# The opening of a decoder layer on eight cores: latent and C's key products first, k by k as x arrives, and the own-row chunks behind them

## The chip, the cores and the metric

One Trainium2 chip, a program on its 8 cores. Each core computes 128 of the 1024 output rows by itself; nothing is exchanged. The time is the device time of the slowest core, in microseconds. The engines are TensorE (PE, with its weight loads as PEld), VectorE (DVE), ScalarE (ACT), GpSimd (POOL) and SyncE (SP), which issues most transfers.

## The reference

One layer of depth 1, sequence 1024, width 1024, all in fp32. Cut to what matters here:

```python
h = rms_norm(x, ln_mix_g)
proj = h @ w_in          # qa ka va | cq ckv kpe | qc kc vc | ga gb gc
ya = diff_attention(qa, ka, va, ...)            # branch A: 4 heads, two maps each, relative bias
yb = mla_attention(cq, ckv, kpe, ...)           # branch B: 8 heads over a latent of 128 + 32 rope
yc = swa_sink_attention(qc, kc, vc, ...)        # branch C: 8 heads on 2 key heads, window of 128
merged = sigmoid(ga)*(ya@p_a) + sigmoid(gb)*(yb@p_b) + sigmoid(gc)*(yc@p_c)
x = x + merged @ w_o
x = x + conv_ffn(rms_norm(x, ln_ffn_g), w_up, conv_w, conv_b, w_down)
```

`ckv` (128 columns) and `kpe` (32) of all tokens are the latent of B, both with an rms norm; `kc` and `vc` are 128 columns each.

## The kernel before

**Layout.** A core holds x turned, eight chunks k of 128 features by 1024 tokens, with its own 128 rows and 2 more (the halo of the convolution) as the last 130 tokens (`OWN`). `h_own` holds these 130 times the gain of the norm. The factor 1/rms of the norm is applied later, to what was projected, so products need not wait for the sums of squares.

**Own-row chunks.** `whole(kind, i, h_own)` is one 128-column piece of a projection for the 130 own rows: eight k, each an fp32 product that the chip runs as two instructions of 130 columns. qc, qa, cq and the gates ga, gb, gc are such chunks. `chunk_out` on DVE copies a result out of PSUM; there are two slots for them, so chunk c waits till c-2 is out. `gate(n)` is one gate's chunk, on PE and on DVE.

**Token products.** Keys, values and the latent of all tokens are computed as tokens by columns (`tokens`), with three products (`mm3`) of halves in a reduced fp32 form for each k: high by high, high by low, low by high. `hT2` holds x's high half (ACT, `high`) and low half (DVE, `h_low`); weights are split likewise (`split` on ACT into `w_hi`; `low` on DVE or POOL into `w_lo`), in three buffers each. A unit of 512 KB is one piece of the weight stream in `PLAN`; SP loads units in that order into four slots of `raw`, each load waiting until the slot's last unit is used, and six early ones into `lent`, the place of the split buffers.

**Order of work.** There is no scheduler: each engine's program is written out, and semaphores with counts tie them. PE first runs the chunks qc 0 to 3 and seven gates with four rounds of `square_sums` (the squares of x, added over features by a product with ones) between them as x arrives. DVE takes the token sums out of PSUM by eight products with the identity, and only then PE begins `tokens` for C's keys and values (its PSUM place was that of the sums). Then come the chunks of qa and cq, norms, C's scores and values with gates between their steps, B's queries, and the keys of A (`ka`, four half blocks of 96 products, 128 x 256), the latent (`lat`, two half blocks of 96 products, 128 x 160), the values of A (`va`, four half blocks). `key_flips` turns normalised keys in PE; `key_out` brings them to SBUF, half on ACT, half on DVE; `value_out` likewise for values. `halves` are the four PSUM pieces of 1024 columns; keys use 2, 3, 0, 1, the latent 2 and 3, values 0, 1, 2, 3. On ACT, the issue of four kinds of transfers for attention A (mask, h_bias, band_a, h_band) stands between the last `key_out` and the first `value_out`. `mirrored` turns the relative bias of C with a product, and DVE's `biases` adds the mask to it.

**Behind.** Attention A, then B in two halves (`attend`), then the projection of B, w_o, and the FFN. At the end of B, ACT loads the own rows of x into `x2` again (L1409), and DVE adds them to each w_o chunk (L2108). After 8 heads of B are done (`x_uv`), SP may also fill 22 further slots with FFN weights.

## Time and profile before

| | |
|---|---|
| median of 3 runs | 551.92 us (549.14 to 553.93) |
| the profiled execution | 557.03 us; span of its slowest core, 555.1 us |
| spans of the 8 cores | 533.7 to 555.1 us |
| PE busy | 494.7 us, 89% of the span |
| DVE / ACT / POOL busy | 54% / 32% / 7% |
| HBM read | 79.85 MB, 145 GB/s over the span |

The profile is one execution, shown for the slowest core. Matmuls are pipelined and their ends are modelled, so rates are read from starts: from one row to a later one, divided by the instructions between. The granted clock (PEclk) is a share of full speed, 2.4 GHz; in a single stretch it is 1 or one half (1.2 GHz). What ended an engine's idle time is inferred from semaphores.

### The profile page before, as it was taken

The numbers are of one execution on the slowest core, as the hardware profiler recorded it, in microseconds if no ns is written. First come the engines' busy times: TensorE is split into PE (matmuls) and PEld (weight loads), VectorE is DVE, ScalarE is ACT, GpSimd is POOL, SyncE is SP. The second block draws the span as 40 slices with busy tenths as digits, with TensorE's granted clock in tenths as the row PEclk, the third lists the DMA queues.
The fourth block names the chain that finished last, engine by engine and source line by source line (L and its number), as shares of the span: only waits on it lengthen the run. The fifth ranks groups of instructions, "written<-read, shape, count | busy, mean of one in ns | idle before, by whom it ended". The sixth has DMA issues, their size and how long they took to land.

```text
span 555.1 us, 9005 instructions; the slowest of 8 cores (533.7 to 555.1 us)
## 1 busy us (share of the span) xinstructions
PE 494.7 (89%) x3618; PEld 444.4 (80%) x3618; DVE 300.6 (54%) x733; ACT 177.2 (32%) x328; POOL 36.8 (7%) x39
## 2 busy tenths in 40 slices
PE   2867796799899889999999988988996899999997
PEld 1755686599899789999965774966886899999995
DVE  1635538743594574471127787975331456555655
ACT  0344203231341312122015454522400344454443
POOL 0300000000300402030130100000000000000000
PEclk9879799999899899999996799999898999999999
DMA  8998414436702601060110010008269999999201
GB/s 206 298 282 249 156 39 147 145 128 213 233 29 70 207 2 58 20 183 13 39 40 0 2 39 0 1 2 270 109 174 305 339 342 324 321 342 371 101 1 39
DMA packets 25413, 81.01 MB, mean 146 GB/s; under 512 B 2908, under 2 KB 6424, under 8 KB 24856
## 3 DMA queue, kind: packets, MB, share of 16 engines
q1 hardware_dynamic: 21920, 75.84, 41.9%
q10 hardware_dynamic: 2920, 3.50, 2.6%
q0 software_dynamic: 528, 1.07, 1.1%
q8 instruction: 29, 0.48, 0.4%
q14 instruction: 16, 0.13, 0.1%
HBM read 79.85 MB, written 0.54 MB: 145 GB/s over the span
## 4 chain that ended last, share of the span: by engine, by line
PE 68%; DVE 12%; DMA 9%; SPq 5%; ACT 3%; issue 2%; POOL 1%; DVEq 0%; ACTq 0%
PE ps L559 64%; PE ps L568 4%; DMA lent<-in_units 4%; DMA x<-in_xT 4%; DMA raw<-in_units 2%; SPq L421 1%; SPq L438 1%; DVE ps L1996 1%; SPq L430 1%; POOL w_lo L398 1%; ACT probs_c L1148 1%; SPq L433 1%; DVE att L1732 0%; DVE bias_a L1942 0%; DVE ps L2029 0%
## 5 line engine op out<-in xcount | busy, mean ns | idle before, releaser
L559 PE MATMUL ps<-w_hi,hT 128*128 128x256 f32 (+1 forms) x688 | 128.0, 288 | 8.2 <-DVE rs L1648 3.9
L559 PEld LDWEIGHTS ps<-w_hi,hT 128*128 128x128 f32 x688 | 110.3, 197 | 9.0 <-DVE rs L1648 4.1
L559 PE MATMUL ps<-w_lo,hT 128*128 128x256 f32 (+1 forms) x344 | 98.6, 287 | 0.0
L559 PEld LDWEIGHTS ps<-h_own,raw 128*128 128x128 f32 x448 | 56.1, 204 | 15.4 <-issue 10.2
L559 PE MATMUL ps<-h_own,raw 128*128 128x130 f32 x448 | 58.3, 291 | 11.2 <-DVE h_own L1563 6.0
L559 PEld LDWEIGHTS ps<-w_lo,hT 128*128 128x128 f32 x344 | 67.6, 197 | 0.0
L559 PEld LDWEIGHTS ps<-hf,raw_y 128*128 128x128 f32 x432 | 49.8, 190 | 2.3 <-issue 1.5
L559 PE MATMUL ps<-hf,raw_y 128*128 128x130 f32 x432 | 50.0, 275 | 1.4 <-DVE hf L2117 1.4
L398 POOL TENSOR_TENSOR w_lo<-raw,w_hi 128x1024 fp32r<-128x1024 f32 (+1 forms) x10 | 22.5, 2268 | 221.9 <-ACT w_hi L1065 221.9
L559 PE MATMUL ps<-w_hi,aT 128*128 128x512 f32 x88 | 32.3, 413 | 0.4 <-DVE w_lo L398 0.4
L1328 ACT ACTIVATE probs<-ps,att 128x1024 f32<-128x1024 f32 x16 | 17.8, 1114 | 20.5 <-DVE att L1998 18.2
L1426 ACT ACTIVATE ff_c<-ps,small 128x128 f32<-128x128 f32 x44 | 19.8, 451 | 14.2 <-PE ps L559 12.2
L559 PEld LDWEIGHTS ps<-hf,raw_x 128*128 128x128 f32 x192 | 22.5, 190 | 0.5
L559 PE MATMUL ps<-hf,raw_x 128*128 128x130 f32 x192 | 22.6, 274 | 0.0
L559 PEld LDWEIGHTS ps<-h_own,lent 128*128 128x128 f32 x96 | 13.7, 228 | 10.6 <-issue 10.6
L1065 ACT ACTIVATE w_hi<-raw 128x1024 fp32r<-128x1024 f32 (+1 forms) x15 | 15.0, 1011 | 21.1 <-DMA raw<-in_units 17.8
L559 PE MATMUL ps<-h_own,lent 128*128 128x130 f32 x96 | 14.0, 314 | 8.5 <-DMA lent<-in_units 8.5
L398 DVE TENSOR_TENSOR w_lo<-raw_y,w_hi 128x1024 fp32r<-128x1024 f32 x10 | 12.2, 1224 | 17.0 <-ACT w_hi L1065 17.0
L1209 ACT ACTIVATE k_sq<-ps 128x1024 f32<-128x1024 f32 (+1 forms) x6 | 5.5, 918 | 46.5 <-PE ps L559 46.5
L1831 DVE TENSOR_SCALAR va<-ps,r_col 128x256 f32<-128x256 f32 x8 | 3.4, 462 | 31.0 <-PE ps L559 31.0
L559 PEld LDWEIGHTS ps<-w_hi,aT 128*128 128x128 f32 x88 | 16.5, 188 | 4.1 <-issue 0.9
L559 PE MATMUL ps<-w_lo,aT 128*128 128x512 f32 x44 | 17.4, 395 | 0.0
(332 smaller groups left out, 815.8 us busy)
## 6 DMA issues: line engine op xcount, KB each, us to landing
raw<-in_units SPq DMA_DIRECT2D x58, 512.0 KB, 4.9
raw_y<-in_units SPq DMA_DIRECT2D x39, 512.0 KB, 16.1
raw_x<-in_units SPq DMA_DIRECT2D x21, 512.0 KB, 17.5
lent<-in_units SPq DMA_DIRECT2D x12, 512.0 KB, 15.4
xs<-in_xT SPq DMA_DIRECT2D x4, 1024.0 KB, 24.1
wide<-tvec POOLq DMA_DIRECT2D x1, 1024.0 KB, 14.6
h_bias<-in_h_mask ACTq DMA_DIRECT2D x2, 512.0 KB
raw<-in_units SPq DMA_DIRECT2D x2, 384.0 KB, 3.9
```

The source lines that it names most:

```text
L398: which.tensor_tensor(lo_of(u)[:, 0:n], raw_of(u)[:, 0:n], hi_of(u)[:, 0:n].bitcast(F32), ALU.subtract)\
L421: sp.dma_start(raw_of(u)[:, 0:n], t["units"][u][:, 0:n]).then_inc(raw_loaded[RAW_SLOT[u]], 16)
L430: sp.dma_start(xs[:, 2 * q:2 * q + 2, :], t["xT"][:, 2 * q:2 * q + 2, :]).then_inc(s(f"x_in{q}"), 16)
L433: sp.dma_start(pos_near, bass.AP(t["pos_row"].tensor, S - 3 * P, [[0, P], [1, 3 * P]]))\
L438: sp.dma_start(pat_h[32 * h:32 * h + rows, at:at + m], t["const"][rows * h:rows * (h + 1), CONST[col][0]:CONST[col][0] + m])\
L559: return pe.matmul(o, a, b, start=start, stop=stop, skip_group_check=True)
L568: return pe.transpose(dst, src, cn("ident"))
L1065: A.activation(hi_of(u)[:, 0:n], raw_of(u)[:, 0:n], ACT.Copy).then_inc(s("unit_hi"), 1)
L1148: A.activation(probs_c[:, hh, :], halves[1][:, hh * 256:(hh + 1) * 256], ACT.Exp, bias=att[:, 16 * Q + hh:16 * Q + hh + 1], accum_out=att[ ...
L1328: A.activation(probs[:, slot, :], ps[0][:, slot * S:(slot + 1) * S], ACT.Exp, bias=att[:, 8 * m + n:8 * m + n + 1], accum_out=att[:, 8 * m ...
L1426: A.activation(ff_c[:, j % 4, part, :], chunk_slot("up", part * FF + j)[:, HALO:T], ACT.Identity, scale=conv(part, 2, j), bias=conv(part, ...
L1996: step(V.tensor_tensor_reduce(out=sc, in0=sc, in1=bias_of(n), scale=1.0, scalar=-3.0e38, op0=ALU.add, op1=ALU.max, accum_out=top))
```

## The change

The latent products and C's keys and values are taken k pair by k pair at the very beginning (`first_pair`), into PSUM banks that stay open over all eight k; x's chunks are loaded one by one between the four weight units that these need, ahead of the own rows. The own-row chunks qc, qa and one gate follow, and five gates are moved behind C's first scores. The sums of x's squares become columns: eight products with one column of ones, and one for the own rows; DVE reads them directly. The latent is normalised, turned and scaled right behind. The `lat` blocks between the keys and values of A are gone; values use PSUM pieces 2, 3, 2, 3. ACT issues the second load of the own rows in attention B's second half, into `x_own`, the place of branch A's gate.

```diff
-PLAN = ([("qc", c, UNIT) for c in range(4)] + units_of(GATES[:GATES_1]) + [("qa", 0, UNIT)] + [("kvc", q, UNIT) for q in range(2)]
-        + [("qa", c, UNIT) for c in range(1, 4)] + [("cq", c, UNIT) for c in range(2)] + units_of(GATES[GATES_1:GATES_2]) + [("uq", 0, 8 * B_QD)] + units_of(GATES[GATES_2:])
+PLAN = ([u for q in range(2) for u in (("lat", q, 4 * LAT), ("kvc", q, UNIT))]
+        + [("qc", c, UNIT) for c in range(4)] + [("qa", c, UNIT) for c in range(4)] + units_of(GATES[:GATES_1])
+        + [("cq", c, UNIT) for c in range(2)] + units_of(GATES[GATES_1:GATES_2]) + [("uq", 0, 8 * B_QD)] + units_of(GATES[GATES_2:])
         + [("ka", g, UNIT) for g in range(2)] + [("uq", 1, 8 * B_QD)] + [("pc", p, UNIT) for p in range(4)]
-        + [("ka", g, UNIT) for g in range(2, 4)] + [("lat", q, 4 * LAT) for q in range(2)]
+        + [("ka", g, UNIT) for g in range(2, 4)]
         + [("va", g, UNIT) for g in range(4)]
...
-N_FIRST = 10
+N_FIRST = 14
 LENT = 2 * SPLIT
 U_MORE = UNIT_OF["wo", LENT]
-LENT_TO = {**{RAW + i: i for i in range(LENT)}, **{UNIT_OF["wo", i]: i for i in range(LENT)}}
-X_AFTER = {1: 0, 3: 1, 5: 2, 7: 3}
+LENT_TO = {**{N_FIRST - LENT + i: i for i in range(LENT)}, **{UNIT_OF["wo", i]: i for i in range(LENT)}}
+OPENING = 4
...
-LOW_ON_POOL = {u: PLAN[u][0] in ("ka", "lat", "va") for u in SPLIT_UNITS}
+LOW_ON_POOL = {u: PLAN[u][0] in ("ka", "va") for u in SPLIT_UNITS}
...
-CHUNKS = ([("qc", c) for c in range(4)] + GATES[:GATES_1] + [("qa", c) for c in range(4)] + [("cq", c) for c in range(2)]
+CHUNKS = ([("qc", c) for c in range(4)] + [("qa", c) for c in range(4)] + GATES[:GATES_1] + [("cq", c) for c in range(2)]
...
+        lat_raw = [ps[1][:, S:S + 3 * LAT], ps[1][:, S + 512:S + 512 + 3 * LAT], ps[0][:, S:S + 2 * LAT]]
+        x_sums, x_own_sums, n_odd = ps[0][:, S + 512:S + 512 + TT], ps[0][:, S + 544:S + 544 + T], ps[0][:, S + 700:S + 701]
...
-        K_AT = (2, 3, 0, 1)
+        K_AT, V_AT = (2, 3, 0, 1), (2, 3, 2, 3)
...
-                    if u >= N_FIRST:
-                        sp.wait_ge(s("unit_used"), UNIT_OF["va", 3] + 1)
+                    sp.wait_ge(s("unit_used"), OPENING if u < N_FIRST else UNIT_OF["va", 3] + 1)
...
+                if u < OPENING:
+                    for k in (2 * u, 2 * u + 1):
+                        sp.dma_start(xs[:, k, :], t["xT"][:, k, :]).then_inc(s("x_first") if k == 0 else s(f"x_in{u}"), 16)
                 if u == 0:
+                    sp.dma_start(const[:], t["const"]).then_inc(s("const_in"), 16)
+                if u == OPENING - 1:
                     for i in range(2):
                         c = slice(4 * i, 4 * i + 4)
-                        sp.dma_start(h_own[:, c], t["xT"][:, c, OWN]).then_inc(s(f"own_in{i}"), 16)
-                if u == 1:
-                    sp.dma_start(const[:], t["const"]).then_inc(s("const_in"), 16)
-                if u in X_AFTER:
-                    q = X_AFTER[u]
-                    sp.dma_start(xs[:, 2 * q:2 * q + 2, :], t["xT"][:, 2 * q:2 * q + 2, :]).then_inc(s(f"x_in{q}"), 16)
-                if u == max(X_AFTER):
+                        sp.dma_start(h_own[:, c], t["xT"][:, c, OWN]).then_inc(s("own_in"), 16)
...
+            def first_pair(kind, pair):
+
+                u = UNIT_OF[kind, pair // 2]
+                n = {"lat": LAT, "kvc": 256}[kind]
+                if kind == "lat":
+                    places = [(tt, lat_raw[tt // 3][:, tt % 3 * LAT:tt % 3 * LAT + LAT], tt % 3 == 0) for tt in range(TT)]
+                else:
+                    places = [(5 + b, halves[2][:, b * 256:(b + 1) * 256], b % 2 == 0) for b in range(3)]
+                wait_split(pe, u)
+                for kk in (2 * pair, 2 * pair + 1):
+                    pe.wait_ge(s("h_lo"), kk + 1)
+                    w = [x[:, kk % 4 * n:kk % 4 * n + n] for x in (hi_of(u), lo_of(u))]
+                    for tt, o, opens in places:
+                        ins = mm3(o, [hidden(kk, a, tt) for a in range(2)], w, kk == 0 and opens, kk == KC - 1)
+                if pair % 2:
+                    ins.then_inc(s("unit_used"), 1)
...
-                for half in range(2):
-                    c = slice(half * 512, half * 512 + 512)
-                    ins = mm(ps[1][:, c], cn("ones"), xs[:, 2 * pair, c], pair == 0, pair == 3)
+                if pair == 0:
+                    pe.wait_ge(s("tvec_copied"), 1)
+                for tt in range(TT):
+                    mm(x_sums[:, tt:tt + 1], xs[:, 2 * pair, tt * P:(tt + 1) * P], cn("ones")[:, 0:1], pair == 0 and tt == 0,
+                       pair == 3)
+                ins = mm(x_own_sums, cn("ones"), xs[:, 2 * pair, OWN], False, pair == 3)
...
+            first_pair("lat", 0)
+            first_pair("kvc", 0)
+            pe.wait_ge(s("const_in"), 16)
+            square_sums(0)
+            pe.wait_ge(s("chk_ready"), 1)
+            mm(n_odd, cn("ones"), chk[:, 4, 0:1], False, True)
+            first_pair("lat", 1)
+            first_pair("kvc", 1)
+            square_sums(1)
+            first_pair("lat", 2)
+            first_pair("kvc", 2)
+            square_sums(2)
+            square_sums(3)
+            first_pair("lat", 3)
+            first_pair("kvc", 3)
...
-            pe.wait_ge(s("x_ss_read"), 1)
-            tokens([UNIT_OF["kvc", 0], UNIT_OF["kvc", 1]], halves[2], 256, (5, 6, 7), 4, hidden)
-            mirrored(0)
+            pe.wait_ge(s("l_nk"), 1)
+            for tt in range(TT):
+                ins = flip(ps[1][:, S + tt * P:S + (tt + 1) * P], lat_tok[:, tt, :])
+            ins.then_inc(s("l_T"), 1)
             whole("qa", 1, h_own)
             norm_sums(NORM_QC, rs[:, 1, :], 4, cn("blk64"))
+            pe.wait_ge(s("l_out"), 1)
+            mirrored(0)
+            whole("qa", 2, h_own)
             mirrored(1)
-            whole("qa", 2, h_own)
             whole("qa", 3, h_own)
+            gate(0)
...
-            keyed(lat_u, 0, 2, LAT, LAT)
+            keyed(va_u[0:2], 0, V_AT[0])
             key_flips(2)
             keys_out(2)
-            keyed(lat_u, 1, 3, LAT, LAT)
+            keyed(va_u[0:2], 1, V_AT[1])
             key_flips(3)
-            keys_out(3)
-            keyed(va_u[0:2], 0, 0)
-            latent_flips(0)
-            latent_flips(1)
             keys_out(4)
-            keyed(va_u[0:2], 1, 1)
-            pe.wait_ge(s("l_out"), 1)
-            keyed(va_u[2:4], 0, 2)
-            pe.wait_ge(s("l_out"), 2)
-            keyed(va_u[2:4], 1, 3)
+            values_out(1)
+            keyed(va_u[2:4], 0, V_AT[2])
+            values_out(2)
+            keyed(va_u[2:4], 1, V_AT[3])
...
+            for pair, unit in enumerate((("kvc", 0), ("lat", 1), None, ("kvc", 1))):
+                if pair == 0:
+                    split("lat", 0)
                 high(2 * pair)
                 high(2 * pair + 1)
+                if unit:
+                    split(*unit)
                 squares(pair)
...
-            split("lat", 0)
             key_square(2)
             key_out(0)
             key_square(3)
-            split("lat", 1)
             split("va", 0)
             key_out(1)
-            key_square(4)
+            split("va", 1)
             key_out(2)
-            key_square(5)
-            split("va", 1)
             split("va", 2)
...
+                if half == 1:
+                    act.wait_ge(s("merged"), 1)
+                    act.dma_start(x_own, t["xT"][:, :, OWN]).then_inc(s("x_again"), 16)
...
-            act.wait_ge(s("x_uv"), B_HEADS)
-            act.dma_start(x2[:], t["xT"][:, :, OWN]).then_inc(s("x_again"), 16)
...
+            for pair, unit in enumerate((("kvc", 0), ("lat", 1), None, ("kvc", 1))):
+                if pair == 0:
+                    low(dve, UNIT_OF["lat", 0])
                 h_low(2 * pair)
                 h_low(2 * pair + 1)
-                gate(2 * pair - 2)
+                if unit:
+                    low(dve, UNIT_OF[unit])
                 square_pair(pair)
-                gate(2 * pair - 1)
-            gate(6)
-            low(dve, UNIT_OF["kvc", 0])
...
+            V.tensor_scalar(a[:, 0:TT], x_sums, 1.0 / D, EPS, ALU.mult, ALU.add)
+            rsqrt(V.tensor_scalar(a[:, TT:n], x_own_sums, 1.0 / D, EPS, ALU.mult, ALU.add), a, y, h)
...
+            dve.wait_ge(s("l_sq"), 1)
+            sq3 = lat_sq.rearrange("p (t n) -> p t n", t=TT)
+            a, it, y, h = (stat[:, m, 0:2 * TT] for m in range(4))
+            step(V.tensor_reduce(a[:, 0:TT], sq3[:, :, 0:P], AX.X, ALU.add))
+            step(V.tensor_reduce(a[:, TT:], sq3[:, :, P:LAT], AX.X, ALU.add))
+            for i, inv in enumerate((1.0 / P, 1.0 / B_ROPE)):
+                v = a[:, i * TT:(i + 1) * TT]
+                step(V.scalar_tensor_tensor(v, v, inv, eps_col[:], ALU.mult, ALU.add))
+            rsqrt_any(a, it, y, h)
+            chunk_out("qc", 0, qc[:, 0, :])
+            for i, o in enumerate(lat_raw):
+                blocks, n = slice(3 * i, min(3 * i + 3, TT)), (3, 3, 2)[i]
+                raw_l = o.rearrange("p (t n) -> p t n", t=n)
+                V.tensor_tensor(kpe[:, blocks], raw_l[:, :, P:LAT], over(y[:, TT + 3 * i:TT + 3 * i + n], [P, n, B_ROPE]), ALU.mult)
+                ins = V.tensor_tensor(lat_tok[:, blocks, :], raw_l[:, :, 0:P], over(y[:, 3 * i:3 * i + n], [P, n, P]), ALU.mult)
+                if i == 0:
+                    chunk_out("qc", 1, qc[:, 1, :])
+            ins.then_inc(s("l_nk"), 1)
+            chunk_out("qc", 2, qc[:, 2, :])
 
             def pack(dst, src, e, tau, count, stride, rows):
...
-            norm(NORM_QC, qc, [sm("g_cq")] * 4, inv=1.0 / C_HD, lacking=True, between=(lambda: chunk_out("qa", 3, qa[:, 3, :]),))
+            chunk_out("qa", 1, qa[:, 1, :])
+            norm(NORM_QC, qc, [sm("g_cq")] * 4, inv=1.0 / C_HD, lacking=True, between=(lambda: chunk_out("qa", 2, qa[:, 2, :]),))
+            dve.wait_ge(s("c_band_in"), 16 * (1 + C_HEADS))
+            dve.wait_ge(s("c_late_in"), 16 * (2 + 12))
+            biases(0)
+            biases(1)
+            chunk_out("qa", 3, qa[:, 3, :])
+            gate(0)
             for e in range(2):
                 for tau in range(2):
...
-                chunk_by("wo", c, x2[:, c, :], x2[:, c, :], ALU.add)
+                chunk_by("wo", c, x2[:, c, :], x_own[:, c, :], ALU.add)
```

On PE, from its first instruction, a row is an instruction's output and inputs with its shape and the semaphores it waits for (`h_own`: own rows; `lent`, `raw`: weights). Before:

```order
L559 MATMUL ps<-sig,small 12x384 [waits pos_in,small_in]
L559 MATMUL ps<-h_own,raw 128x130 [waits own_h,raw_loaded0]
L559 MATMUL ps<-h_own,raw 128x130 x3
L559 MATMUL ps<-h_own,raw 128x130 [waits own_h]
...
L559 MATMUL ps<-xs,const 128x512 [waits x_sq_pair]
L559 MATMUL ps<-xs,const 128x512
L559 MATMUL ps<-h_own,lent 128x130 [waits raw_loaded20,ch_evac]
...
L559 MATMUL ps<-w_hi,hT 128x256 [waits low_dve,x_ss_read]
```

The same engine and place in the changed kernel (`w_hi,hT` and `w_lo,hT`: token products, 160 columns for the latent and 256 for C):

```order
L561 MATMUL ps<-sig,small 12x384 [waits pos_in,small_in]
L561 MATMUL ps<-w_hi,hT 128x160 [waits h_lo,low_dve]
L561 MATMUL ps<-w_lo,hT 128x160
L561 MATMUL ps<-w_hi,hT 128x160 x2
...
L561 MATMUL ps<-w_hi,hT 128x160 [waits h_lo]
...
L561 MATMUL ps<-w_hi,hT 128x256 [waits h_lo,low_dve]
...
L561 MATMUL ps<-const,xs 128x1 [waits tvec_copied,x_sq_pair,const_in]
L561 MATMUL ps<-const,xs 128x1 x7
L561 MATMUL ps<-xs,const 128x130
```

The token products now stand first and wait for each chunk's low half (`h_lo`), no longer for the sums.

On ACT, between the keys and the values of A (`k_sq`: squares of keys or of the latent, `ka`: key_out, `va`: value_out, `w_hi`: a weight split). Before:

```order
L1209 ACTIVATE k_sq<-ps 128x1024 [waits k_sq_read,unit_used]
L1065 ACTIVATE w_hi<-raw 128x640 [waits unit_used,raw_loaded1]
L1065 ACTIVATE w_hi<-raw 128x1024 [waits unit_used,raw_loaded2]
L1216 ACTIVATE ka<-ps,small 128x512 [waits a_kT]
L1209 ACTIVATE k_sq<-ps 128x640 [waits k_sq_read,kv_first]
...
L1272 DMA mask<-in_mask 128x1024 [waits ch_evac]
...
L1278 DMA h_band<-tvec 32x1x128 x4
L1226 ACTIVATE va<-ps,r_col 128x256 [waits kv_first]
```

And in the changed kernel:

```order
L1244 ACTIVATE k_sq<-ps 128x1024 [waits k_sq_read,unit_used]
L1089 ACTIVATE w_hi<-raw 128x1024 [waits unit_used,raw_loaded2]
L1250 ACTIVATE ka<-ps,small 128x512 [waits a_kT]
L1089 ACTIVATE w_hi<-raw 128x1024 [waits unit_used,raw_loaded3]
...
L1295 DMA mask<-in_mask 128x1024 [waits ch_evac]
...
L1301 DMA h_band<-tvec 32x1x128 x4
L1258 ACTIVATE va<-ps,r_col 128x256 [waits kv_first]
```

The first split behind the last key square is now that of va 0, whose products come next on PE; before, it was one of the latent, with that of va 0 behind it. The order of the transfers and value_out is the same as it was.

## Rows read from the trace of the kernel before

**Rows 1.** The cores: span and mean granted clock.

```profile
core 3: 555.1 us, clock 0.947
core 4: 533.7 us, clock 0.974
```

**Rows 2.** Windows: length, busy of PE, PEld, DVE, ACT, POOL, clock, DMA share, GB/s.

```profile
0.00:64.40 64.40, 39.07 (x212) 32.35 (x212) 29.24 (x73) 20.60 (x19) 5.35 (x13) 0.91 0.83 239
...
100.00:120.00 20.00, 16.32 (x136) 14.76 (x137) 13.11 (x35) 7.70 (x31) 0.00 (x0) 1.00 0.42 132
```

**Rows 3.** Timeline of ACT: start, length, work [idle before, and what ended it].

```profile
19.48 2.19 ACT L1102 ACTIVATE hT<-xs,small 128x1024 fp32r<-128x1024 f32 x2 [17.01 <-DMA xs<-in_xT]
...
45.62 2.19 ACT L1102 ACTIVATE hT<-xs,small 128x1024 fp32r<-128x1024 f32 x2 [1.59 <-DMA xs<-in_xT]
```

**Rows 4.** Timeline of PE in the opening: chunks, token products, mirrored band.

```profile
33.65 6.45 PE L559 MATMUL ps<-h_own,lent 128*128 128x130 f32 x32 [4.62 <-DMA lent<-in_units]
...
41.65 3.75 PE L559 MATMUL ps<-h_own,lent 128*128 128x130 f32 x32
...
64.41 0.58 PE L559 MATMUL ps<-w_hi,hT 128*128 128x256 f32 x1 [3.93 <-DVE rs L1648]
...
75.43 1.88 PE L559 MATMUL ps<-wide,const 128*128 128x512 f32 x4
```

**Rows 5.** Timeline of DVE: first step of the position check, first low halves.

```profile
16.79 0.17 DVE L1587 TENSOR_SCALAR sig<-pos 128x9 int32<-128x9 int32 x1
...
22.05 2.47 DVE L1566 SCALAR_TENSOR_TENSOR hT<-xs,small,hT 128x1024 fp32r<-128x1024 f32 x2
```

**Rows 6.** Chain that ended last: latent half block, then value half block.

```profile
226.69 10.69 PE ps L559 x96
...
238.25 11.36 PE ps L559 x96
```

**Rows 7.** Timeline: norm of qc (DVE), C's first scores, B's queries (PE).

```profile
85.23 0.70 DVE L1524 SCALAR_TENSOR_TENSOR rs<-ps,eps_own 128x260 f32<-128x260 f32 x2
...
89.57 0.76 DVE L1539 SCALAR_TENSOR_TENSOR merged<-merged,small,rs 128x520 f32<-128x520 f32 x1
...
100.18 1.13 PE L559 MATMUL ps<-kc,merged 64*128 64x256 f32 x8 [0.29 <-DVE rs L1521]
...
137.37 2.44 PE L559 MATMUL ps<-lq,raw 128*96 128x130 f32 x16
```

**Rows 8.** Timeline of ACT, PE, ACT's queue and POOL between keys and values.

```profile
214.28 1.03 ACT L1209 ACTIVATE k_sq<-ps 128x1024 f32<-128x1024 f32 x1 [10.93 <-PE ps L559]
...
237.21 1.04 PE L568 MATMUL ps<-const,nk 128*128 128x128 f32 x8
...
238.30 0.36 ACTq L1272 DMA_DIRECT2D mask<-in_mask  x1
...
238.96 1.05 ACT L1065 ACTIVATE w_hi<-raw 128x1024 fp32r<-128x1024 f32 x1
...
239.15 2.40 POOL L398 TENSOR_TENSOR w_lo<-raw,w_hi 128x1024 fp32r<-128x1024 f32 x1 [19.26 <-ACT w_hi L1065]
...
240.09 2.59 ACTq L1278 DMA_DIRECT2D h_band<-tvec  x4
...
249.65 0.84 ACT L1226 ACTIVATE va<-ps,r_col 128x256 f32<-128x256 f32 x2 [9.06 <-PE ps L559]
```

**Rows 9.** The chain again: the second load of the own rows.

```profile
405.92 19.47 DMA x<-in_xT
```

**Rows 10.** By tile: w_o's and the residual's products, of core 3, then core 4.

```profile
L559 PE MATMUL ps<-merged,lent x96: 272/275/426, 413.5 to 432.8; 128*128 128x130 f32 x96
L559 PE MATMUL ps<-const,x x16: 273/275/275, 438.1 to 439.8; 128*128 128x128 f32 x16
...
L559 PE MATMUL ps<-merged,lent x96: 272/275/277, 398.5 to 411.4; 128*128 128x130 f32 x96
L559 PE MATMUL ps<-const,x x16: 273/275/275, 416.7 to 418.4; 128*128 128x128 f32 x16
```

180 lines of the change are left out of this document (63 added, 117 removed).

## The prediction

> **What bounds the kernel now.** I read the cores first [rows 1]: core 3 has the longest span, 555.1 us, core 4 the shortest, 533.7, at almost the same granted clock, so the slowest core is late by waits, not by work. The sum below is core 3's. The profiled execution took 557.0 us, 1.9 more than that span and 5.1 more than the median of the three runs, 551.9; I work out a difference and take it off the median.
>
> Then the stretch before the token products [rows 2]: in 64.4 us TensorE is busy for 39.1, at a granted clock of 0.91. ScalarE's rows say what the start waits for [rows 3]: the first megabyte of x is there at 19.48 us, the fourth at 45.62. PE meanwhile works through own-row chunks as weights land, at two speeds: 32 instructions of 130 columns took 6.45 us after a pause, at the low clock (0.20 each), and 3.75 later (0.117) [rows 4]. Its first token product starts only at 64.41, after 3.93 us of waiting for DVE's sums of x, and the 72 of them fill the time to 75.43 [rows 4]: 11.0 us, where 72 at the later rate (96 in 11.36 us, 0.118 each [rows 6]) are 8.5. **A pause of 3.9 us so costs another 2.5 at 1.2 GHz behind it.** From the token products on, PE is nearly the only bound: latent blocks (96 of 160 columns, 10.69 us) and key and value blocks (11.36) follow each other without idle time [rows 6]. The last long wait is for the second load of the own rows of x: 19.47 us of it stand in core 3's chain [rows 9].
>
> **The opening.** PE's queue now begins with pair 0 of the latent products, which needs the low half of x chunk 0. On DVE, that lies behind the position check, which took from 16.79 to 22.05 [rows 5] (5.3 us; it waited behind the first own-row chunk then, waits only for small inputs now and starts at about 7), the low half of the first latent weights (0.7 us as 640/1024 of a 1024-column one) and h_low itself (1.24, half of the 2.47 in [rows 5]): 14.0 us. For the arrival of chunk 0 I estimate 10 us from the bytes ahead of it; a lower end is 8, the upper the 19.48 of [rows 3], with which PE would begin at 23. Nearest is the low end, since half a megabyte is wanted and most of what was queued ahead is moved behind.
>
> A pair of k is 48 latent products at 10.69/96 = 0.111 (5.35 us), 18 of C's keys and values at 0.118 (2.1 us) and the sums of x. These are of a shape that the trace lacks: nine 4-byte products, each two instructions, eight of them with one column. I price all 18 at a chunk's 0.114 to 0.117, 2.1 us; the bounds are 1.7 (if the one-column ones cost three quarters of that) and 3.6 (0.20, the slow rate of [rows 4]). The old sums of a pair took about as long, so this edit is worth nothing either way. One pair: 9.5 us at full clock; the first is taken 2.3 us longer, since PE comes out of a pause. Pair 0 ends at 25.8, pair 3 at 54.3. Its data come in time if x's last chunks land by about 36 us; 7.5 MB are queued ahead of them and not 10.5 MB as for the 45.62 of [rows 3], and at that same rate this is 34. The thinnest place is the third kvc pair, which needs the low half of the second kvc weights, and DVE makes that behind chunk 7.
>
> Own-row chunks follow. Four qc and qa 0 at 1.83 each, the latent transposes (0.9), qa 1, the norm sums of qc (0.5), the first mirrored band (1.9) and qa 2 lead to 70.9, with half a microsecond of waiting for DVE, which has the latent norm (some 4 us of short steps) ahead of its first copies out. **A new wait stands there**: the second mirrored band needs biases(0), and DVE now does that behind the norm of qc. In the old run this norm took from 85.23 to 90.33 [rows 7], 5.1 us, plus 1.2 for the bias; with DVE beginning it at 67.3 and one copy between, PE stands from 70.9 to 75.5 (4.6 us, and 1.5 at low clock behind). Then band, qa 3, gate 0, transposes, cq twice, gates 1 and 2: C's first scores come at **93 instead of 100.18** [rows 7], though they now have the latent products (21.4 us) behind them and five gates fewer (9.2 us).
>
> The five gates now lie between these scores and the latent queries (137.37 before [rows 7]). PE idled there for 3.7 us from 100 to 120 [rows 2], in the small waits of C's softmax, and 0.6 outside; going through the chain again with one or two gates more in each gap, 2.4 remain. 93 + 37.2 + 9.2 - 1.9 = 137.5. **At that point nothing is gained or lost**; all of the gain is the latent work that no longer comes later: 2 x 10.7 us and the 0.9 of transposes, **-22.3 us**. The rows of core 4 would reach this point later than before, since its x came sooner: the opening mainly brings the late cores to the early ones.
>
> **Two waits take the latent blocks' place.** First, ScalarE splits va 0 behind key_square(3), the square of the keys' last half block. Before, that weight was split while latent products ran. Now PE wants it as soon as it has transposed (0.9 us). From rows of that stretch [rows 8]: square 1.03, split 1.05, POOL's low half 2.40, 0.3 between them, is 4.8 us after the keys' end: **3.9 idle and 2.5 at low clock**, as before the first token product [rows 4]. Second, PE's third value block reuses the PSUM half of the first and so waits for value_out(0). On ScalarE this stands behind key_out(3) and the issue of mask, h_bias, band_a and four h_band transfers. Those issues began 0.05 us after the last key transposes and held ScalarE's queue from 238.30 to 242.68 [rows 8]; nobody waited, as value_out(0) was due at 249.65. Now PE waits: 4.5 and the two copies of 0.84 make **5.4 idle and 2.5 at low clock**. DVE's half of value_out(0) lies behind a key_out and eight short steps on kpe and is ready at about 4.1 by my estimate, so ScalarE's is the later. Together **+14.3 us**. Bounds of each low-clock part: 0 (if the rate does not fall) and 3.
>
> **The own rows in B.** The load that took 19.47 us beside the burst of FFN weights [rows 9] is issued some 20 us earlier, ahead of that burst, and has till the first w_o chunk, some 30 us. Its issue holds ScalarE's queue for about as long as mask's, 0.36 [rows 8], while ScalarE waits for DVE's next maxima; I take nothing for it, and 0.7 at most if it delays that exponential. Its price in PE time is read between cores: from the first w_o product to the residual's transposes core 3 needs 24.6 us, core 4 18.2, with the same instructions [rows 10]. **-6.4 us** on core 3, at most 7 (core 4 still waits a little); on a core like core 4 near 0.5. The FFN behind is PE's own time and moves with it.
>
> **Sum**: 0 - 22.3 + 14.3 - 6.4 = -14.4 us; 555.1 becomes 540.7, the profiled execution 542.6, and the median 551.9 - 14.4 = **537.5 us**.
>
> **A rule that speaks against it.** The k-by-k order makes PE wait for x in the middle of its products. [Rows 4] show what such pauses cost, 0.20 instead of 0.117 us each for 6.45 us. The Trainium skill ("TensorE: Matmul & The Clock Gate", section "Loop structure matters more than you think") names a loop that waits for a DMA before each k's matmuls as the bad one, because TensorE turns cold. That page would have the whole opening at half rate, which is rival C.
>
> **Rivals.**
> A, 0.62: as above, 537.5; its own range 531 to 544.
> B, 0.14: one or both of the new value-stage waits is not there, or costs no clock. For it: ScalarE's queue may get the issues out faster when DMA is idle. Against: the order of ScalarE's instructions leaves no way around. Without both, 523; without the clock part, 532.5.
> D, 0.16: the opening is held by x after all. [...] If the last x lands at 41 to 45.6, PE loses 3 to 9 us: 541 to 547.
> C, 0.08, the slower side: PE outruns x in every pair and pauses each time. Its place is the wait for h_lo in pairs 1 to 3. All 264 products then run at the low clock: 4 x (48 x 0.09 + 18 x 0.095) = 24 us, of which 2.3 is counted, +21.6: 559. It decides from the point where x's chunks come further apart than PE needs, 9.5 us per pair; in the old run a megabyte came each 7.7 us, which speaks against it.
> That the products aren't moved at all is excluded by the instruction order.
>
> **Range and chances.** A and most of D and B: 525 to 547. About 1% is what a measurement of this kernel can tell from no change, so faster means below 546.4 and slower above 557.4: A, B and most of D are faster, 0.85; the end of D and a mild C, 0.09; C, 0.06.
>
> **What would show it.** PE's first 160-column product near 14 us, pair 3's end near 54; x's last chunk by 36; C's first scores near 93 and the latent queries near 137; an idle stretch of some 4 us before the first value block that ends on POOL's w_lo, and one of some 5 us before the third that ends on ScalarE's va; no DVE wait for x before the w_o chunks, and 18 us between them and the transposes. It is wrong if the first value block starts right behind the transposes (B), if PE's waits for h_lo sum to over 3 us (D), or if the clock stays low beyond the first pair (C).

## The result: 1.2% slower

Against 553.9 us for the kernel before the changed kernel takes 569.9 us (median of 10 runs each). The comparison takes only runs in which no die ran at a lower clock than the other, while the medians contain others, and the times and ratios below are of such runs where nothing else is said: the ratio is **1.0119, 95% interval 1.0067 to 1.017**. Timed again on another chip, it took 557.6 and 558.7 us against 551.0 to 552.8. Forecast were 537.5 us and a range of 525 to 547: the prediction was wrong.

The page of the slowest core, core 5: its span, busy time of each engine, and PE's busy share and granted clock in 40 slices of the span, in tenths.

```profile
span 552.5 us, 9093 instructions; the slowest of 8 cores (542.2 to 552.5 us)
...
PE 502.1 (91%) x3674; PEld 456.2 (83%) x3674; DVE 292.8 (53%) x706; ACT 177.1 (32%) x328; POOL 33.1 (6%) x37
...
PE   1999996999979988798698998989899899999997
...
PEclk9969597999999999989799599799899999999999
```

PE is busy for 7.4 us more than on core 3 before (494.7). Each slice is 13.8 us. Third and fifth read 6 and 5 tenths of the clock where PE's share is 9: PE works there without a pause, but slower.

**The stages.** Of the profiled executions, core 3 before [rows 1] and core 5 after have these starts, read from the first instruction of each kind (us):

| | before, core 3 | forecast | after, core 5 | after, all cores |
|---|---|---|---|---|
| first token product | 64.4 | 14 | 13.7 | 12.8 to 14.1 |
| token products of the opening end | 75.6 | 54.3 | 70.1 | 63.4 to 72.7 |
| C's first scores (halo) | 98.0 | | 108.1 | |
| C's first scores | 100.2 | 93 | 110.0 | 103.3 to 112.8 |
| B's queries | 137.4 | 137.5 | 154.5 | 147.1 to 157.9 |
| values of A end | 284.6 | 276.7 | 291.2 | 283.0 to 291.4 |
| first w_o product | 413.5 | | 419.1 | 408.6 to 419.1 |
| residual's products | 438.1 | | 435.5 | 425.0 to 435.5 |

From core 3 to core 5 that is +17.1 us up to B's queries, -10.5 from there to the end of the values (forecast -8.0: less 22.3, more 14.3), -1.0 through the attentions and -8.2 at w_o (forecast -6.4): -2.6, the difference of the spans. Core 3 before was itself slow from B's queries to the end of the values: in the medians of the eight cores that stretch went from 144.5 to 136.4 us, -8.1, which is the forecast. So all that was lost was lost ahead of B's queries. The profiled execution, 554.3 us, was shorter than each of the ten; what the spread of the opening between cores does to the others is told below.

**The opening.** PE's instructions on core 5, from the timeline (start, length of the row, operation, tiles, count); the token products start 0.11 us apart at full clock and 0.21 at half:

```profile
13.66 0.47 PE L561 MATMUL ps<-w_hi,hT 128*128 128x160 f32 x1 [6.75 <-DVE hT L1582]
...
24.26 0.41 PE L561 MATMUL ps<-w_lo,hT 128*128 128x256 f32 x1
...
27.88 1.88 PE L561 MATMUL ps<-const,xs 128*128 128x1 f32 x16
29.63 0.47 PE L561 MATMUL ps<-xs,const 128*128 128x130 f32 x2
29.93 0.28 PE L561 MATMUL ps<-sig,const 128*128 128x1 f32 x2
30.07 0.33 PE L561 MATMUL ps<-w_hi,hT 128*128 128x160 f32 x1
...
31.35 0.58 PE L561 MATMUL ps<-w_hi,hT 128*128 128x160 f32 x2
...
41.62 0.40 PE L561 MATMUL ps<-w_hi,hT 128*128 128x256 f32 x2
...
51.96 1.84 PE L561 MATMUL ps<-const,xs 128*128 128x1 f32 x16
53.66 0.47 PE L561 MATMUL ps<-xs,const 128*128 128x130 f32 x2
53.97 2.22 PE L561 MATMUL ps<-const,xs 128*128 128x1 f32 x16
...
56.97 0.63 PE L561 MATMUL ps<-w_hi,hT 128*128 128x160 f32 x2
...
68.97 0.28 PE L561 MATMUL ps<-w_lo,hT 128*128 128x256 f32 x1
```

There is no wait after 13.66: x is always there in time. The first 48 latent products take some 10.4 us (0.22 each), full rate comes only at the end of the pair. Sixteen one-column instructions follow (the sums of squares); 1.3 us behind them the products fall to half rate from 31.35 to 41.62. After the next sixteen, at 42.46, nothing falls. Within the thirty-two at 51.96 to 56.04 the clock falls at 55.3, and half rate holds until 68.97. The granted clock of the same core says it too (stretch, length, PE busy, granted clock, DMA share, GB/s):

```profile
31.20:41.60 10.40, 10.40 (x51) 0.51 0.74 235
41.60:56.50 14.90, 14.90 (x130) 0.96 0.10 36
56.50:69.00 12.50, 12.50 (x61) 0.50 0.00 1
```

On core 3 the clock fell once, within the thirty-two (half rate from 49.4 to 63.1 us), and the opening ended at 64.2; on core 0 it fell behind the sums of pairs 0, 1 and 3, and the opening ended at 72.7. In the six traces whose opening has these sums in this form (this one, and after again, early bias, value waits, own late and own again below), the clock fell within or behind the thirty-two on all 48 cores, and behind a run of sixteen on some of them only.

**The waits that were forecast.** PE's waits before the second mirrored band, the first value block, the third, as its timeline and the chain that ended last (start, length) have them:

```profile
90.84 3.75 PE L561 MATMUL ps<-wide,const 128*128 128x512 f32 x4 [4.73 <-DVE bias_c L1643]
```

```profile
230.01 1.06 ACT w_hi L1089
...
231.24 2.35 POOL w_lo L402
...
233.72 14.22 PE ps L561 x96
...
261.48 0.74 ACTq L1296
...
262.26 0.58 ACTq L1298
...
265.52 0.13 ACT va L1258
...
266.65 13.35 PE ps L561 x97
```

4.73 us for the bias (forecast 4.6), 3.79 for POOL's low half of va 0 (3.9), 5.62 for ScalarE's va behind its DMA issues (5.4). The blocks behind take 14.22 and 13.35 where a value block took 11.36 [rows 6]: 2.9 and 2.0 us of low clock (2.5 each were forecast). The products of w_o and the residual's lie 16.4 us apart now, on core 5 as on all others [rows 10]:

```profile
L561 PE MATMUL ps<-merged,lent x96: 272/275/277, 419.1 to 430.1; 128*128 128x130 f32 x96
L561 PE MATMUL ps<-const,x x16: 273/275/275, 435.5 to 437.2; 128*128 128x128 f32 x16
```

### The profile page after: what moved, and what is told of

Read it like the earlier page. It is cut to its first block, busy times and chain, and to the rows that moved or that the text cites. A ratio compares the mean times of both kernels' runs of the same rounds, so it can differ in the third digit from the quotient of the medians.

```text
span 552.5 us, 9093 instructions; the slowest of 8 cores (542.2 to 552.5 us)
## 1 busy us (share of the span) xinstructions
PE 502.1 (91%) x3674; PEld 456.2 (83%) x3674; DVE 292.8 (53%) x706; ACT 177.1 (32%) x328; POOL 33.1 (6%) x37
## 4 chain that ended last, share of the span: by engine, by line
PE 78%; DVE 12%; DMA 3%; ACT 2%; issue 2%; POOL 1%; ACTq 1%; SPq 0%; DVEq 0%; POOLq 0%
PE ps L561 75%; PE ps L570 3%; DMA raw<-in_units 2%; DVE ps L2004 2%; POOL w_lo L402 1%; DMA pos<-in_pos 1%; DVE ps L2037 1%; ACT w_hi L1089 1%; ACTq L1301 0%; DVE bias_a L1950 0%; DVE kb L1929 0%; DVE w_lo L402 0%; DVE probs L2026 0%; ACT probs L1348 0%; DVE merged L2166 0%
## 5 line engine op out<-in xcount | busy, mean ns | idle before, releaser
L561 PE MATMUL ps<-w_hi,hT 128*128 128x256 f32 (+1 forms) x688 | 144.3, 310 | 21.4 <-POOL w_lo L402 7.5
L561 PEld LDWEIGHTS ps<-w_hi,hT 128*128 128x128 f32 x688 | 123.5, 219 | 23.7 <-issue 21.9
L561 PE MATMUL ps<-w_lo,hT 128*128 128x256 f32 (+1 forms) x344 | 106.0, 308 | 0.0
L561 PEld LDWEIGHTS ps<-w_lo,hT 128*128 128x128 f32 x344 | 75.3, 219 | 0.0
L561 PE MATMUL ps<-h_own,raw 128*128 128x130 f32 x448 | 52.6, 276 | 1.9 <-DVE sig_c L1509 1.3
L561 PEld LDWEIGHTS ps<-h_own,raw 128*128 128x128 f32 x448 | 51.0, 190 | 2.9 <-DVE sig_c L1509 1.5
L402 POOL TENSOR_TENSOR w_lo<-raw,w_hi 128x1024 fp32r<-128x1024 f32 x8 | 19.3, 2428 | 231.0 <-ACT w_hi L1089 230.9
L561 PE MATMUL ps<-kb,qb 96*128 96x512 f32 x32 | 18.0, 690 | 0.0
L561 PE MATMUL ps<-pT,lat_tok 128*128 128x130 f32 x128 | 16.0, 277 | 0.8 <-DVE y_f L2031 0.8
L561 PEld LDWEIGHTS ps<-pT,lat_tok 128*128 128x128 f32 x128 | 15.2, 193 | 1.3 <-DVE y_f L2031 1.3
```

The source lines that it names most:

```text
L402: which.tensor_tensor(lo_of(u)[:, 0:n], raw_of(u)[:, 0:n], hi_of(u)[:, 0:n].bitcast(F32), ALU.subtract)\
L561: return pe.matmul(o, a, b, start=start, stop=stop, skip_group_check=True)
```

## Experiments on the opening

**Wide sums.** The x sums write 128 equal columns into the PSUM half that is free until the first own-row chunk (which now waits until DVE has read them):

```diff
-    mm(x_sums[:, tt:tt + 1], xs[:, 2 * pair, tt * P:(tt + 1) * P], cn("ones")[:, 0:1], ...)
+    mm(x_wide[:, tt * P:(tt + 1) * P], xs[:, 2 * pair, tt * P:(tt + 1) * P], cn("ones"), ...)
```

> The changed kernel, but each product that sums x's squares gives 128 equal columns (a 128x128 piece of ones instead of one column of it) into a PSUM half that is free then; same number of products. Theory A (a run of one-column products counts as rest for the clock, though PE is busy in it): behind the first low stretch at full speed, no further fall; the opening ends near 58.5 us on every core instead of 63.4 to 72.7, because 264 token products at 0.111 to 0.118 us and 72 sum products at 0.11 are 38.4 us, and the first 62 of them at low clock add 6.5; C's first scores near 98 instead of 103 to 113; 8 to 12 us off the slowest core. Theory B (the clock falls from the load as a whole, or from the start out of rest): the stretches at 0.21 us each stay, and so does the time, within 3 us.

The opening ended at 57.3 to 58.8 us on the eight cores, C's first scores came at 97.7 to 99.5. On core 5 the granted clock stayed at 1.00 to the end of the opening:

```profile
27.00:58.50 31.50, 31.50 (x281) 1.00 0.41 130
```

The instructions did not get dearer: sixteen of 128 columns take 1.78 us, sixteen of one column 1.70. Spans 536.7 to 541.6; two runs took 543.4 and 544.6 us, the kernel before beside them 549.7 to 554.2. Theory A holds, B falls. All six traces with wide sums, latent products first and no whole-array products ahead of them (below) agree: on their 48 cores the opening ended at 56.6 to 59.4 us, and once up the clock did not fall in it.

> The kernel with wide sums once more, timed, for its ratio to the kernel before. If the one-column sums alone put the change on the slow side: clearly faster than before, ratio 0.98 to 0.99, where the change itself gave 1.012.

The forecast ratio was not met: the five runs took 561.3 to 563.3 us, against 549.7 to 550.9 for the kernel before. In each of them some cores ran about 20 us longer than in the first timing. The trace has that time behind the opening: cores 0 and 1 took 141.7 us from the last value product to w_o where the others took 125.0 to 128.0, and cores 2 and 3 took 135.7 us and more from the residual's products to the end where the others took 117.0, at a granted clock of 0.91 over the span. The opening repeats the first timing's: it ends at 57.0 to 58.9 on all cores, and cores 4 to 7 span 536.0 to 544.0 at 0.95 to 0.97. So what the wide sums are worth in time rests on the first timing and on the small products' 0.9876 below.

**Spread sums.** The one-column products stay, but each stands alone, two instructions behind three token products of the next pair.

> The changed kernel, but its one-column products stand singly, one behind each three token products of the next pair, instead of in runs of 16 and 32. Theory A1 (the unbroken run is what lets the clock fall): as with the wide sums, opening ends near 58.5 us, 8 to 12 us off the slowest core. [...] Theory B (load as a whole): no change.

The opening ended at 62.3 to 69.6 us, against 63.4 to 72.7 in the change: the clock still fell on all eight cores. On core 1 the rate halves at 31.36 in the midst of the mixed stretch, and at 55.1 again. So it does not take an unbroken run, and A1 falls. In time nothing is gained: spans 543.6 to 555.8, and 557.7 and 557.8 us against 549.7 to 554.2 for the kernel before.

**One-column products elsewhere, and their control.** Sixteen products (32 instructions) are added behind the first half block of A's keys, to the kernel with wide sums, with one column and with 128.

> The kernel with wide sums plus 16 added fp32 products (32 instructions) of one column, ones by ones, into an unused place of PSUM, behind the first half block of A's keys, in a stretch that runs at full clock. Theory A (one-column products count as rest for the clock): they take some 3.4 us, and behind them the key blocks fall to 0.21 us a product on most or all cores for 7 to 12 us: from the first key product to the end of the second half block some 24.4 + 3.4 + 4 to 6 us. Theory B (the falls of the opening come from its load as a whole, or from the start out of rest): 24.4 + 3.4 us and no fall.

> The control of the run before: the same 16 added products at the same place, with 128 columns each. Theory A: 24.4 + 3.6 us from the first key product to the end of the second half block, no fall of the clock on any core. Theory B: the same as with one column.

The second half block, 96 products, took 12.8 to 13.1 us on seven cores of eight with one column (11.6 on core 1), 11.6 on all eight with 128. Core 3 with one column, then with 128 (same columns as above; the second stretch holds the added ones' end and the turned queries):

```profile
164.60:168.80 4.20, 4.20 (x40) 1.00 0.00 0
168.80:181.80 13.00, 13.00 (x99) 0.87 0.00 1
```

```profile
166.00:170.20 4.20, 4.20 (x40) 1.00 0.00 0
170.20:181.90 11.70, 11.70 (x101) 1.00 0.00 1
```

This is the cause shown away from the opening: the same engine, equally busy, with DMA at rest. The other falls near there, in the half blocks before and behind this one, all stand in or behind a wait of PE (0.8 us and more); the added products had none ahead. The forecast of 4 to 6 us was too high: some 12 to 16 products at half rate cost 1.2 to 1.5. The fall itself is the same as in the opening, its length is not: it held for 3.4 us (6.8 on core 4, where it began within the added products), there for 10.2 to 17.1. What differs is what runs behind it, 256-column products here and 160-column ones there; that this is the reason is argued from the rows, and the next two runs bear on it.

**Values first.** The wide sums, with C's 256-column products ahead of the latent ones in each pair.

> The kernel with wide sums, but in each k pair C's key and value products (256 columns, 18 of them) stand ahead of the latent products (160 columns, 48), with their weights loaded and split first. In the runs so far the first low stretch began with 48 latent products on every core and ended only 1.2 to 3.6 us after the first 256-column product, while the low stretches that began with 256-column products lasted 3.6 to 5.7 us. Theory C (160-column products hold the high clock but do not bring it back): the clock is up after some 4 to 5 us, the opening ends near 53 to 54 us instead of 58, C's first scores near 94; 4 us off the time. Rival (out of rest the clock needs its 13 us whatever runs): opening ends at 58 as before, no gain.

Core 5 leaves half rate at 18.6 us instead of 27, 5.3 us after its first product, and now within the latent products:

```profile
13.30 0.55 PE L563 MATMUL ps<-w_hi,hT 128*128 128x256 f32 x1 [7.16 <-DVE hT L1585]
...
17.62 0.63 PE L563 MATMUL ps<-w_hi,hT 128*128 128x160 f32 x2
...
18.73 0.39 PE L563 MATMUL ps<-w_hi,hT 128*128 128x160 f32 x2
```

Cores 0, 1, 3, 5 and 7 end the opening at 54.1 to 55.5, as theory C has it. Cores 2, 4 and 6 end at 59.6 to 62.0: there the second latent weights are late (DVE's w_lo), PE waits 2.2 to 3.5 us, and 1 to 2 us behind the wait the latent products run at half rate to their end:

```profile
39.92 0.34 PE L563 MATMUL ps<-w_hi,hT 128*128 128x160 f32 x1 [3.52 <-DVE w_lo L404]
...
40.88 0.62 PE L563 MATMUL ps<-w_hi,hT 128*128 128x160 f32 x2
```

No run of the kernel before took under 568.8 us beside it, so its times are not used.

**Something to do before the first product.** Five more of the very first 32x12 products; then seven whole-array ones.

> The kernel with wide sums plus five more copies of the very first product (32x12 by 384 columns, 1.4 us each at low clock) into an unused place of PSUM, right behind it, where PE waits for the low half of x chunk 0; their result is not used. If the first 13 us of token products at low clock are the price of coming out of rest alone, the first product stays at 13 to 14 us and the first low stretch shrinks by the 6 to 7 us in which PE now works: 3 us less or so (7 us at half rate); opening ends near 55 instead of 58, C's first scores near 95; 3 us off the time. Rival: the low half of x pairs 1 to 3 is now late, and nothing is gained (in the run with wide sums the low halves of pair 1 were there at 20.7 us, of pair 3 at 36.9, 8 and 13 us ahead of PE, which speaks against it); or 32x12 products do not raise the clock.

> The kernel with wide sums plus seven added fp32 products of a whole array (128x128 by 256 columns, from the small table of gains, result not used) in PE's rest ahead of the first token product. Seven at low clock are some 6 us. Theory C, with the added point that the 32x12 products of the earlier warm start used too little of the array: the clock is up before or soon after the first latent product, opening ends near 52 to 54 us instead of 58; 4 to 6 us off. Rival: as with the 32x12 products, nothing changes and the first 48 latent products stay at 0.22 us each.

The small products ran for 7.8 us, 0.65 us an instruction from the first to the last, and the latent products behind them still took 0.22 each to 23.8 us. Opening 57.2 to 58.8, as without them; ratio 0.9876 (0.9843 to 0.9908). Since the opening is that of the wide sums, this is taken as their ratio too (their own two runs, 543.4 and 544.6 against 549.7 to 554.2, give some 0.986). The whole-array ones did it on five cores of eight: opening 51.2 to 51.9. On the other three it stayed at 57.0 to 57.8. Core 0, then core 4:

```profile
6.30 6.00 PE L563 MATMUL ps<-small 128*128 128x256 f32 x14
13.12 0.31 PE L563 MATMUL ps<-w_hi,hT 128*128 128x160 f32 x1 [0.81 <-DVE hT L1588]
13.27 0.28 PE L563 MATMUL ps<-w_lo,hT 128*128 128x160 f32 x1
```

```profile
5.30 5.49 PE L563 MATMUL ps<-small 128*128 128x256 f32 x14
12.96 0.31 PE L563 MATMUL ps<-w_hi,hT 128*128 128x160 f32 x1 [2.16 <-DVE hT L1588]
...
13.22 0.62 PE L563 MATMUL ps<-w_hi,hT 128*128 128x160 f32 x2
```

Core 4 starts at full rate (0.15 and 0.11 us between starts) and falls with the third product, and then stays at half rate for the other latent products. The three cores that fell had rested 1.83, 2.16 and 3.80 us, the five that did not 0.81 to 1.32 and, one of them, 2.20. So how fast the latent products run hangs on the state in which they find the clock: they hold it and do not bring it back. The transfers are not what slows them: from 13 to 23 us the DMA share is 1.01 on core 0 and 1.04 on core 4.

## Experiments on the other terms

**Early bias.** `biases(0)` is done between the norm sums of qc and the rest of its norm.

> The changed kernel, but DVE adds biases(0) between the norm sums of qc and its root instead of behind the norm. If the wait of 4.7 us before the second mirrored band is DVE's order alone, it goes and C's first scores come 4 to 6 us earlier, 4 to 6 us off the time. Rival: DVE bounds this stretch as a whole (25 of 40 us busy, in long chains), the wait turns up before C's scores, and nothing is gained, within 1 us.

From the end of the opening to C's first scores it is 32.7 to 33.0 us now on all eight cores, where the change has 39.1 to 40.1: 7 us, the wait and its half rate. Nothing took its place. Ratio 1.0018 (0.9967 to 1.0068).

**Value waits.** On ScalarE `split("va", 0)` goes ahead of `key_out(0)`, `value_out(0)` ahead of the four kinds of DMA issues.

> The changed kernel, but ScalarE splits va 0 one place earlier, ahead of key_out(0) and the square of the last half block, and value_out(0) stands ahead of the issue of mask, h_bias, band_a and h_band. If the two waits have the causes that the prediction named: the idle 3.8 us before the first value block (on POOL's w_lo) and the 5.6 before the third (on ScalarE's va) go, and with them some 2.6 and 1.7 us at low clock; last key block to end of the values 13 us shorter, same on all cores; time 12 to 13 us less. Rival: another releaser stands right behind each (DVE's half of value_out(0), at about 4.1 us by the prediction's estimate, the raw unit's load, the far biases that then start late): 4 to 7 us less.

Less than half of it: from the start of the last key block to the end of the values it is 68.2 us in the median of the cores, where the change has 73.4. The wait ahead of the first value block is gone: key block and the first two value blocks follow each other (core 0: 213.4 to 251.0, 288 products). But part of it has moved to the front of the last key block, which waits for DVE's turned queries (`qb`) for 3.36 us on all eight cores instead of 1.56, with low clock behind. The split of va 0 comes earlier, so POOL now makes its low half at the same time as DVE writes `qb`, and that step takes 2.50 us; in the change it takes 0.69, with POOL at rest (core 3, 210.28). Core 0:

```profile
210.47 2.34 POOL L402 TENSOR_TENSOR w_lo<-raw,w_hi 128x1024 fp32r<-128x1024 f32 x1 [11.39 <-ACT w_hi L1089]
```

```profile
210.87 2.50 DVE L1823 TENSOR_TENSOR qb<-qf,rs 96x520 f32<-96x520 f32 x1
```

```profile
213.42 0.49 PE L561 MATMUL ps<-w_hi,hT 128*128 128x256 f32 x1 [3.36 <-DVE qb L1823]
```

The wait ahead of the third value block is 4.26 us instead of 5.62 and has DVE's name:

```profile
256.15 0.55 PE L561 MATMUL ps<-w_hi,hT 128*128 128x256 f32 x1 [4.26 <-DVE va L1858]
```

The rival's releaser, then: DVE's half of value_out(0) behind eight steps on kpe, due 4.1 us behind the keys by the prediction's own estimate. Ratio 1.0051 (1.0012 to 1.009), 0.7% below the change's, with intervals that overlap.

**The own rows loaded late**, as before the change:

> The changed kernel with only one part undone: the own rows of x are loaded again behind attention B, into x2, as before. If that part works as the prediction says: from the first w_o product to the residual's products 18 to 25 us on the slow cores instead of 16.4, 2 to 8 us more on them. Rival: with the opening changed the load meets no burst and takes no longer, within 1 us.

> The changed kernel with the own rows loaded late, once more, timed. By the trace of the first run of it (16.4 to 25.0 us from the first w_o product to the residual's, against 16.4 on all cores of the change): the slowest core 2 to 8 us later, ratio to the kernel before 1.015 to 1.025 where the change gave 1.012. Rival: the slowest core is set by the opening and is seldom the one that waits for this load, then within 0.3% of the change.

In the two traces the residual's products begin 16.4 to 25.7 us behind the first of w_o, on eight of the sixteen cores over 21 us; in the change 16.4 on all. Core 0 of the first run, to hold against core 5 above:

```profile
L561 PE MATMUL ps<-merged,lent x96: 272/275/426, 418.3 to 437.9; 128*128 128x130 f32 x96
```

Two runs of the second timing took 567.2 and 567.3 us, against 549.7 to 550.9 for the kernel before beside them: 1.031, above the 1.015 to 1.025 forecast, where the change, on other chips, is at 1.012. The part is worth some 10 us, and in both traces the slowest core is one that waits (23.5 and 25.1 us); the rival falls.

## Putting the parts right

> Wide sums, biases(0) early, and both value waits: va 0 split one place earlier; value_out(0) ahead of key_out(3) on ScalarE and on DVE (so ahead of the DMA issues and of DVE's eight steps on kpe), and PE asks for the last key_out only behind the third value block. Each term as the trace of its own run gives it: opening 5 to 14 us shorter, biases 7, first value wait 3.8 + 2.6, second 5.6 + 1.7: about 33 us less than the changed kernel's slowest core, some 525 us. The rival of the earlier run with value waits, DVE's half behind the kpe steps, is taken away here: if the third value block still waits over 1 us, a further releaser exists.

Wide sums, early bias and both value waits mended on ScalarE and DVE: **0.9678 (0.9649 to 0.9707)**, runs from 530.5 us (some 525 forecast). Between the fourth key block and the last value product PE had one wait left, 2.9 to 3.8 us on all eight cores, for POOL's low half of va 3, whose split stood behind the DMA issues. The 3.36 us ahead of the fourth key block stay, here and in the kernel at the end of this section.

> The kernel with three parts mended (wide sums, biases(0) early, both value waits), plus values first in each pair, plus va 3 split ahead of key_out(3), because the trace of that run shows 2.9 us of waiting for POOL's w_lo of va 3. If both theories hold: 4 us less in the opening and 3 (and perhaps 1 at low clock) in the values: 7 us less, some 525 us. Rival: the opening does not gain (then 530), and the order of the splits delays key_out(3).

Opening 54.5 to 56.1 instead of 57 to 58.7, but C's scores at 90.2 to 93.0 instead of 90.5 to 92.3: the latent products now end last, and ScalarE and DVE begin the latent norm later by what PE gained. The rest of the values came without a wait. In this profiled execution it took 135.7 us from the residual's products to the end on all cores instead of 117.0, at granted clocks of 0.91 to 0.93 over the span, so the time (median 548.9 us, the kernel before 578.9) is not set beside the others.

> The three mended parts (wide sums, biases(0) early, both value waits), va 3 split early, latent products first as in the change, and nine whole-array products ahead of the first token product (seven left a rest of over 2 us on some cores, and those fell back). Theory: opening ends near 52 us on nearly all cores, C's first scores near 85, the values without a wait: 6 us less than the three mended parts by the opening and 6 by va 3, ratio to the kernel before some 0.945 to 0.95. Rival: nine are too many and delay the first product by 1 us or more, or C's scores don't come sooner because DVE is the bound there.

> The same kernel as warm_mended, timed again beside the change itself. By the spans of the undisturbed cores of its first run, 510 to 519 us, against 531 to 549 for the kernel before: ratio 0.94 to 0.95.

With latent products first and nine whole-array products ahead, the opening ended at 51.1 to 53.0 on all sixteen cores of two traces, C's scores at 84.7 to 86.5. On core 0 of the second the granted clock was 1.00 all through:

```profile
13.00:51.50 38.50, 38.41 (x339) 1.00 0.72 209
```

The eight runs of the first timing took 538.6 to 583.2 us; in its trace cores 6 and 7 span 536.5 and 539.1 us at a granted clock of 0.92, the others 510.6 to 518.7. Of the eight runs of the second only one, 521.4 us, is of the kind that the ratio takes; the profiled one, 521.2 us, misses it narrowly, with one die 1.1% longer than the other (spans 509.7 to 519.4). The kernel before took 551.0 to 552.8 on the same chip: some **0.945**, from one run, without an interval.

> The change itself again, on the same chip as the mended kernel. From its first timing: 1.007 to 1.017 of the kernel before, the opening ending between 63 and 73 us, spread between the cores by where the clock fell.

The opening ended between 63.6 and 76.0 us, a wider spread than in the first trace; two runs took 557.6 and 558.7 us.

## Why the prediction was wrong

Step by step:

- **Start of the products**, 14 forecast, 13.7 measured: right. **x in time** (rival D): right, no wait for it on any of the cores; in pairs 1 to 3 DVE's low halves were ready at least 6.5 us ahead, and x's last chunk was there by 33.3 to 35.3 us (34 and 36 forecast).
- **The pairs of k** failed. The prediction priced the 18 instructions of the sums at a chunk's 0.114 to 0.117 with a bound of 3.6 us, asked only how long they take, and so put the new form of the sums at nothing against the old one. They do take that (27.88 to 29.93, 2.05 us). Their price stood elsewhere: behind them the clock fell. By rows of core 5: 48 products from 31.35 to 41.62 at 0.21 instead of 0.11, 4.9 us, and 58 from 56.47 to 68.97, 6.0. The wide sums take these away on every core.
- **The first pair** was mis-sized: the prediction took 2.3 us for coming out of a pause, from chunks and value products after waits. But the latent products stayed at half rate for all of their 10.4 us, and nearly all of the 256-column products behind them too. On core 5 the first pair took 16.4 us where 9.5 + 2.3 were counted, the second 14.3 for 9.5, the last two 25.7 for 19.0: 4.6 + 4.8 + 6.7 = 16.1, and less 0.3 for the earlier start the 15.8 between 70.1 and 54.3. So the one-column sums are some 11 us of it; mending them alone gives a ratio near 0.986 to 0.988, where 0.974 was forecast.
- **The price of the opening in time** is set by the worst of eight cores. One fall is cheap (core 3, 64.2), three are not (core 2 of after again, 76.0), and the traces deal them out differently. The kernel before had its own spread there: its first token product stands at 59.2 to 65.0. In the first trace of the change the worst core's opening ended at 72.7 us, in the five others with the same sums at 76.0 to 76.9. This is probably why the timed runs came out slower than the profiled execution; single runs have no trace, so it is not shown.
- **Bias wait, both value waits, latent work gone, C's gaps**: the waits right to 0.3 us in idle time each (4.73, 3.79, 5.62 against 4.6, 3.9, 5.4). Only the half rate behind them was off: 2.9 and 2.0 for 2.5 each, and some 2.3 for 1.5 behind the bias (early bias gained 7 us for a wait of 4.7). The terms shown for the bias end at 73.6 us (67.3 + 5.1 + 1.2), not at 75.5; what makes up the rest is that the copy between waits for qa 2, and DVE's norm stands for 2.67 us there in the trace. 44.5 us between C's scores and B's queries were forecast and measured on core 5.
- **Own rows**: the mechanism right, its size 8.2 instead of 6.4 against core 3, and above the bound of 7, since the two now lie 16.4 us apart and not 18.2; in time some 10.
- **Two readings of the rows before.** The prediction called the granted clocks of cores 3 and 4 almost the same, 0.947 and 0.974, and concluded that the slow core is late by waits and not by work. The difference is 0.027 of some 550 us, up to 15 of the 21.4 us between the cores (an estimate from these numbers; low clock in idle time costs nothing): what waits do to the clock behind them may already have been most of it. And 7.7 us for a megabyte of x is the last interval alone; from 19.48 to 45.62 us it is 8.7 on average. That did no harm, as x was in time.
- **Rival C** had the right time (559; 551.9 times the ratio is 558.5) by luck, with the wrong mechanism. It made PE pause in each pair; the trace has no pause. The Trainium skill ("TensorE: Matmul & The Clock Gate", section "Loop structure matters more than you think") has as the bad loop one with a long DMA wait between the matmuls. No core of the change shows a wait there; cores 2, 4 and 6 of values first do, once each, for DVE and not for a DMA, 2.2 to 3.5 us with half rate behind, and there the trace agrees with the page that such a wait costs the clock.

What stays open: why a core falls behind one run of sixteen one-column products and not behind the next (core 5: behind the sums of pair 0, not of pair 1), which is not told by the order of the work, since cores with the same instructions differ.

## What to carry to other kernels

A product's price is not only its time: look at what the products that are added or moved do to the clock of those behind them, and count a busy engine at half rate as a wait. A sum by a column of ones can be written 128 columns wide where PSUM is free, at next to no cost in time (0.08 us for sixteen instructions). Where a queue is reordered, list for each buffer who fills it and what now stands ahead of that on every engine: three such waits were foreseen here to 0.3 us by that, and a few moved lines took them away. After such a move look at the neighbours too: one of the three came back in part, 1.8 us of it, one block earlier.

## What the runs showed of the hardware

- Sixteen fp32 instructions of one column take 1.70 us (0.106 each), of 128 columns 1.78 (0.111); products in the reduced form take 0.11 each with 160 columns and 0.118 with 256. In this kernel the time of one hardly depends on its columns.
- Behind or within runs of one-column products the clock fell by half, in busy stretches without any idle time, for 10.2 to 17.1 us where 160-column products followed and for 3.4 (once 6.8) where 256-column ones did. With thirty-two in a row it fell on all 48 cores of six traces in the opening, and on seven of eight in the control.
- 160-column products ran at full clock for 48 in a row where they found it high, and at half for 48 in a row where they found it low. 32x12 products did not raise it in 7.8 us; among whole-array ones of 256 columns it rose 2.7 to 5.7 us behind the first, on 23 of 24 cores.
- The granted clock of the very first stretch reads 1.00 (core 5, 13.0 to 31.2 us) while the products there start 0.22 us apart: before the first recorded change the column can't be trusted, the rate can.
- A step of DVE of 96x520 elements took 0.69 us with POOL at rest and 2.50 us beside a step of POOL of 2.34 us (value waits, core 0; all eight cores wait 1.8 us longer for it).
